# Attention of a decoder step: two decode steps share one score bank, one maximum, one exponential and one turn, and a list scheduler orders the stage

**Profiler page.** The page is one execution under the profiler, slowest core; times in us unless marked ns, Lnnn a source line. Parts: engine busy times, 40 slices in busy tenths (PEclk is TensorE's granted clock), DMA queues, the critical chain, the costliest instruction groups (busy, mean ns, idle before and its releaser), DMA issues. The chain is left out here.

```text
span 3296.6 us, 54852 instructions
## 1 busy us (share of the span) xinstructions
PE 2911.4 (88%) x17753; PEld 1487.4 (45%) x17753; DVE 1371.1 (42%) x2711; ACT 974.8 (30%) x2230; POOL 443.8 (13%) x780
## 2 busy tenths in 40 slices
PE   4999999987899999999997899739999999999940
PEld 1444444445566666666665455423333333333310
DVE  2333333325667877878876455550000000000019
ACT  0222222224456656666664011100111111111114
POOL 0000000002333322222221010000000000000015
PEclk7999999998899999999998999859999999999975
DMA  8322211109999888776764654229999576665659
GB/s 275 117 97 94 75 46 41 45 29 311 323 318 312 294 268 289 243 254 225 243 204 146 191 187 150 75 88 327 330 325 359 198 251 224 223 227 176 222 194 348
DMA packets 278810, 687.82 MB, mean 209 GB/s; under 512 B 29135, under 2 KB 30415, under 8 KB 278471
## 3 DMA queue, kind: packets, MB, share of 16 engines
q1 hardware_dynamic: 208414, 455.13, 41.4%
q0 software_dynamic: 64656, 219.07, 18.6%
q10 hardware_dynamic: 5528, 11.02, 0.9%
HBM read 604.22 MB, written 80.90 MB: 208 GB/s over the span
## 5 line engine op out<-in xcount | busy, mean ns | idle before, releaser
L472 PE MATMUL z<-w_in_sb,hT 128*128 128x512 f32 (+1 forms) x1360 | 600.2, 595 | 0.6 <-ACT hT L519 0.6
L472 PEld LDWEIGHTS z<-w_in_sb,hT 128*128 128x128 f32 (+1 forms) x1360 | 248.8, 187 | 303.5 <-issue 303.3
L938 POOL DMA_DIRECT2D v_ring<-cache_v x512 | 277.2, 541 | 769.7 <-issue 766.7
L1015 PE MATMUL ps_turned<-ident,k_ring 128*128 128x128 f32 x2048 | 305.6, 288 | 12.9 <-DVE kTs L1212 12.9
L1971 PE MATMUL e_gu<-wg,xT 128*64 128x512 f32 x1312 | 294.4, 602 | 16.5 <-DMA wg<-w_exp_gate 16.4
L1015 PEld LDWEIGHTS ps_turned<-ident,k_ring 128*128 128x128 f32 x2048 | 231.0, 145 | 167.7 <-issue 142.1
L1999 PE MATMUL e_y<-wd,ehT 128*64 128x512 f32 x1312 | 292.4, 598 | 13.7 <-DMA wd<-w_exp_down 13.7
L1113 ACT ACTIVATE kTs<-ps_turned 128x512 f32<-128x512 f32 x384 | 224.8, 599 | 244.0 <-PE ps_turned L1015 240.5
L1971 PE MATMUL e_gu<-wu,xT 128*64 128x512 f32 x1312 | 290.2, 595 | 6.1 <-DMA wu<-w_exp_up 6.1
L2042 DVE TENSOR_TENSOR hh<-e_gu,sg 128x512 f32<-128x512 f32 x41 | 28.4, 692 | 580.4 <-PE e_gu L1971 580.4
L1139 ACT ACTIVATE p_probs<-p_scores,neg_chunk_max 128x512 f32<-128x512 f32 (+3 forms) x320 | 196.8, 625 | 46.8 <-DVE neg_chunk_max L1256 46.6
(11 more groups left out here) (318 smaller groups left out, 3459.5 us busy)
## 6 DMA issues: line engine op xcount, KB each, us to landing
v_ring<-cache_v POOLq DMA_DIRECT2D x512, 256.0 KB, 4.5
k_ring<-cache_k SPq DMA_DIRECT2D x512, 256.0 KB, 4.3
wg<-w_exp_gate SPq DMA_DIRECT2D x33, 2048.0 KB, 9.9
wu<-w_exp_up SPq DMA_DIRECT2D x33, 2048.0 KB, 11.5
wd<-w_exp_down SPq DMA_DIRECT2D x33, 2048.0 KB, 9.4
scratch_y<-y SPq DMA_DIRECT2D x41, 512.0 KB, 9.1
V<-w_ada SPq DMA_DIRECT2D x10, 2048.0 KB, 8.0
w_in_sb<-w_in SPq DMA_DIRECT2D x5, 2048.0 KB, 18.5
```

The costliest lines, as they stand in the source:

```text
L472: last = pe.matmul(z[0:R, c, :], hT[:, k, 0:R], w[:, k, c * 512:(c + 1) * 512], start=(k == 0), stop=(k == KD - 1))
L938: eng.dma_start(ring[:, u, j, :], cache[0, ds(page, 1)].rearrange(layout)).then_inc(arrived[u], 16)
L1015: last = pe.transpose(turned("turn_k", n, h)[:, j * P:(j + 1) * P], k_ring[:, n % K_RING, j, h * P:(h + 1) * P], ident[:])
```

**Old kernel.**

| | us |
|---|---|
| median of three runs | 3295.75 |
| the profiled execution | 3298.65 |
| its span, first to last instruction | 3296.6 |
| attention: stream of steps and heads on PE | 757.1 to 1784.1 |
| PE busy over the span | 2911.4 (88%) |
| DVE, ACT, POOL busy over the span | 1371.1, 974.8, 443.8 |

**Computes.**

```python
def diff_attn_sample(q, k_new, v_new, k_past, v_past, lam):
    s_past = jnp.einsum('bqhmd,bkhmd->bhmqk', q, k_past, preferred_element_type=jnp.float32) * scale
    s_new = jnp.einsum('bqhmd,bkhmd->bhmqk', q, k_new, preferred_element_type=jnp.float32) * scale
    s_new = jnp.where(causal, s_new, NEG)
    p = jax.nn.softmax(jnp.concatenate([s_past, s_new], axis=-1), axis=-1)
    a = (p[:, :, 0] - lam * p[:, :, 1]).astype(v_new.dtype)
    return (jnp.einsum('bhqk,bkhe->bqhe', a[..., :n_past], v_past)
            + jnp.einsum('bhqk,bkhe->bqhe', a[..., n_past:], v_new))
```

**Modification.** Two steps of a sequence become a pair m (64 pairs). `score` of the second step adds to the same bank: its queries stand 16 columns further in `q_all`, so that rows 32h to 32h + 15 belong to the first step and 32h + 16 to 32h + 31 to the second, each getting zeros from the other step's matmul. One `maximum`, one `exps` and one `turn_p` serve the pair. `keep_p` writes two tiles, each with the other step's columns left at zero, and the two `times_v` add up in one bank; `keep_o` follows the second. The weighing keeps rows of the two halves apart: `sum` only scales the first part and adds up the sums, a new piece `add` adds one pair's product to `o_all`, and at the end of the stage one matmul swaps the two halves' maxima and sums, and a short chain on DVE and ACT brings them to one scale.

`attention_order` is new: `attention_pieces` lists every piece with its engine, a cost, a due time and the pieces it waits for; a list scheduler then takes, for the engine that can start soonest, the piece with the least due time (a change of the array's shape on PE adds to it), keeps an account of the three banks and of the landing of loads, and sorts the pieces by start. The due times of heads grow with the number of key blocks (`blocks` and `begun`).

```diff
-STEP_AT = (
-    (((0.17, 0.19, 0.42, 0.95), 0.12, 2.25, 0.1, 0.82, 0.76, 1.35, 4.9, 0.02),
...
+TILED = {"score": 1, "times_v": 1, "p_score": 2}
+AHEAD = {"turn_k": -1.01, "keep_k": -2.16, "score": 0.18, "maximum": 0.13, "exps": 0.74, "turn_p": 0.51,
...
+    blocks = [g // H + 1 + HEAD_WEIGHT for g in range(NT * H)]
+    begun = [sum(blocks[:g]) / sum(blocks) * 2 * PAIRS for g in range(NT * H + 1)]
...
+    for n in range(2 * PAIRS):
+        j = n // 2
+        for h in range(H):
+            piece(("turn_k", n, h), n, ("load_k", n))
+            piece(("keep_k", n, h), n, ("turn_k", n, h), ("score", n - 2))
+        kept = [("keep_k", n, h) for h in range(H)]
+        piece(("score", n), n, *kept, ("exps", j - 1) if n % 2 == 0 else ("score", n - 1))
+        piece(("times_v", n), n, ("keep_p", j), ("load_v", n), ("keep_o", j - 1) if n % 2 == 0 else ("times_v", n - 1))
...
+            soonest = min(s[0] for s in starts)
+
+            def rank(s):
+                switch = SWITCH if e == "PE" and TILED.get(s[1][0], 0) != tiling else 0
+                return pieces[s[1]][2] + switch + (s[0] - soonest) * LATE
+            pick = min((s for s in starts if s[0] <= soonest + LOOK[e]), key=rank)
+            if best is None or pick[0] < best[0]:
+                best = (*pick, e)
...
                 def score(n):
+                    second = n % 2
                     for h in range(H):
                         wait_kept(pe, "turn_k", n, h)
-                    waited(pe, e_done, n)
+                    if not second:
+                        waited(pe, e_done, n // 2)
                     for h in range(H):
-                        last = pe.matmul(ps_s[32 * h:32 * h + 32, :], q_all[:, n // STEPS, h, :], kTs[:, n % 2, h, :],
-                                         start=True, stop=True, skip_group_check=True)
+                        last = pe.matmul(ps_s[32 * h:32 * h + 32, :], q_cols(n // STEPS, h, second), kTs[:, n % 2, h, :],
+                                         start=(second == 0), stop=(second == 1), skip_group_check=True)
...
+                def times_v(n):
+                    m, second = n // 2, n % 2
+                    if not second:
+                        wait_kept(pe, "turn_p", m)
+                        waited(pe, o_kept, m)
                     pe.wait_ge(v_in[n % V_RING], 16 * PS * (n // V_RING + 1))
...
+                def keep_p(m):
+                    waited(dve, pv_done, 2 * (m - 1))
+                    wait_turned(dve, "turn_p", m)
+                    for second in range(2):
+                        mine = slice(2 * DQ * second, 2 * DQ * (second + 1))
+                        ins = v.tensor_copy(pT[:, m % 2, second].rearrange("p j (h c) -> p (j h) c", h=H)[:, :, mine],
+                                            turned("turn_p", m).rearrange("p (g c) -> p g c", c=32)[:, :, mine])
+                    ins.then_inc(bank(bank_kept, "turn_p", m), 1)
...
+                def add_pair(m):
+                    b, k = m // PPS, m % PPS
+                    waited(dve, added, m)
+                    dve.wait_ge(o_kept, m + 1)
+                    v.scalar_tensor_tensor(out=o_all[:, b, :], in0=o_steps[:, k, :], scalar=wt[:, b % 2, k:k + 1],
+                                           in1=o_all[:, b, :], op0=ALU.mult, op1=ALU.add).then_inc(added, 1)
...
+                pe.matmul(ps_o[:, 0:2 * DB], swap, both[:].rearrange("p a b -> p (a b)"), start=True, stop=True).then_inc(swapped, 1)
+                pe.wait_ge(scaled, 1)
```

More of the change, by code:

```diff
@@ L693, in constants @@
     for b in range(DB):
-        for r in row[used]:
+        for r in row:
             pick[r, b, r // 32, DQ * b + rq[r]] = 1
@@ L714, in constants @@
     }
-STEP_AT = (
[8 rows of a table removed]
-)
-HEAD_AT = (
[4 rows of a table removed]
-)
-def attention_order():
[L737 to L749, removed]
-            if n + 1 + K_RING < steps:
-                put(t + turn[H - 1] + 0.01, "load_k", n + 1 + K_RING)
-        if 0 <= n < steps:
-            put(t + score, "score", n)
-            put(t + score + top, "maximum", n)
-            put(t + score + exps, "exps", n)
-        if n >= 1:
-            put(t + p_turn, "turn_p", n - 1)
-            put(t + p_turn + p_keep, "keep_p", n - 1)
-            put(t + values, "times_v", n - 1)
-            put(t + values + o_keep, "keep_o", n - 1)
-            if n % STEPS == 0:
-                for k, what in enumerate(("gap", "weigh", "sum")):
-                    put(t + values + o_keep + 0.05 * (k + 1), what, n // STEPS - 1)
-    for g in range(heads):
-        i, h = g // H, g % H
-        C, t = i // 4 + 1, 10.0 * g
-        first, spread, top, exps, gap, rows, mixed, apart, turn, keep, values, o_keep = HEAD_AT[C - 1]
-        if h == 0 and i >= 2:
-            put(t - 16.0, "load_q", i)
-        for c in range(C):
-            ts = t - 10 + first + 10.0 * c / C * spread
-            put(ts, "p_score", g, c)
-            put(ts + top, "p_maximum", g, c)
-            put(ts + top + exps, "p_exps", g, c)
-            tc = t + mixed + apart * c
-            put(tc, "combine", g, c)
-            put(tc + turn, "turn_a", g, c)
-            put(tc + turn + keep, "keep_a", g, c)
-        put(ts + top + gap, "p_gap", g)
-        put(ts + top + max(gap, exps) + 0.05, "p_weigh", g)
-        put(t + min(rows, mixed - 0.01), "p_rows", g)
-        tv = tc + turn + keep + values
-        put(tv, "p_values", g)
-        put(tv + o_keep, "p_keep_o", g)
-        if h == H - 1:
-            put(tv + o_keep + 0.1, "store_o", i)
-    return [what for _, _, what in sorted(at)]
@@ new lines @@
+PAIRS = DB * STEPS // 2
+PPS = STEPS // 2
+PIECE_COST = {"turn_k": 0.436, "keep_k": (0.72, 0.62), "score": 0.858, "maximum": 0.93, "exps": 0.95, "turn_p": 0.436,
+              "keep_p": 0.82, "times_v": 0.858, "keep_o": 0.3, "gap": 0.8, "weigh": 0.25, "sum": 1.9, "add": 0.38,
+              "p_gap": 0.4, "p_weigh": 0.24, "p_rows": 1.0, "p_keep_o": 0.3}
+PIECE_ENGINE = {"PE": ("turn_k", "score", "turn_p", "times_v", "p_score", "turn_a", "p_values"),
+                "ACT": ("exps", "keep_o", "weigh", "p_exps", "p_weigh", "keep_a", "p_keep_o"),
+                "DVE": ("keep_p", "maximum", "gap", "sum", "add", "p_maximum", "p_gap", "p_rows", "combine")}
@@ L1181, in _ @@
                         p_keep_o(*where)
+                act.wait_ge(apart_ready, 1)
+                nc.scalar.activation(apart[:], apart[:], ACT.Exp).then_inc(apart_exps, 1)
             @block.vector
@@ L1207, in _ @@
                 dve.wait_ge(q_made, 2)
+                dve.wait_ge(pT_zeroed, 1)
                 def keep_k(n, h):
@@ L1292, in _ @@
                     elif what == "sum":
-                        sum_steps(*where)
+                        sum_rows(*where)
+                    elif what == "add":
+                        add_pair(*where)
                     elif what == "p_maximum":
```

296 lines of the change are left out of this document (224 added, 72 removed), and 11 rows, old and new, of tables (HEAD_AT, STEP_AT).

**After the run.** The kernel now needs 1.6% less time.

The changed kernel takes 3239.3 us (median of four runs, 3235.8 to 3241.1) against 3292.1 for the kernel before (3287.8 to 3296.9): ratio 0.984, 95% interval 0.982 to 0.986. It is faster by 53 us where 80 were forecast, inside the range. The profiled execution took 3241.0 us, its span is 3239.4. The stream of steps and heads lasts from 754.6 to 1723.1 us on PE, 968.5 us against 1027.0: 58.5 less, so the gain is there. The windows of the changed kernel, cut at the maxima of steps 0, 16, 32 and so on, answer to the earlier trace rows (the last ends at the last maximum); columns as there.

The account below looks back on a forecast made before the run. The attention stage was taken as bound first by cache loads, then by PE. From 3298.65 us profiled, minus 79 (stage) and 3 (end) gave 3217; with the median 2.9 lower, 3215 was said, range 3150 to 3270.

Parts of the forecast that it names:

- PE's work: Attention stage on PE: work from start-to-start prices falls by 47 us to 858 us, with 64 fewer turns of probabilities.
- The efficiency of 0.905: Attention stage: PE's work over stream length, taken from the old fourth row and neighbours; 858 / 0.905 = 948 us for 1027.
- the spread: Prompt heads redistributed over the eight sequences, so PE work per eighth is 97 to 119 us, near the transfers' 105 to 110.
- Rival (3): V loads: pages come late for products side by side; under 18 us at 9.2 us trips, slower case median 3310; chance 0.05.
- The signs: Stage: nearly equal eighths (112 to 130 us), each over 260 GB/s; first eighth longer, seventh shorter by 20 us or more.
- DVE and ACT "nothing of their own": Attention stage: DVE falls by about 84 us and ACT loses 64 exponentials and evictions, but neither was the limit; no gain.
- The tail: Between last product with V and final selection: PE's wait falls from 7.95 to about 5 us, minus 3.
- Rival (1): Attention stage: the waits go too, PE at 0.97 of its work, 885 us; median 3151; chance 0.15.
- Rival (1b): Attention stage: the loads alone are the limit, 271 MB at 325 GB/s, 834 us; median 3100; chance 0.02.
- Rival (2): PE in the stage: the granted clock falls to 0.91, 948 to 1010 us; median 3276; chance 0.08.
- Rival (4): List scheduler: planner's costs are off and packing too tight; efficiency 0.84, as in the second row, 1021 us; chance 0.06.
- The transfers of an eighth: Attention stage: each eighth's transfers stay about 34 to 36 MB, 105 to 110 us at 325 GB/s.

Follow-up runs that it names:

- Pairs alone: The changed kernel with its pairs, but ordered by the fixed grid of the kernel before instead of the list scheduler; 3232.9 us.
- swap_first: The changed kernel with the swap and final selection matrices loaded on SP before the last store of the prompt's outputs; 3229.1 us.
- best_plan_numbers_swap: The list of plan_knows_pool, with V's page numbers read before the slot wait and the swap matrix loaded first; 3187.3 us.
- plan_knows_pool: The changed kernel with the planner's account of K and V loads given a serial issue queue, so the list differs; 3200.0 us.
- page numbers ahead: POOL reads a step's four V page numbers before waiting for the slot; 3211.2 us on the changed kernel, 3294.0 us on the kernel before.
- v_in_one_transfer: The changed kernel with a step's four V pages loaded as one 1 MB transfer from fixed cache places, without the page table; 3189.3 us.

**Why the prediction was right, and where its sizes were off.**

The direction and the range held; the likeliest time was 24 us too low. By its steps:

- **PE's work** was the sure term: 858 us forecast, 858 by the changed kernel's own starts. A score directly before a product costs 0.88 where 0.86 was taken, a product before a score 0.90 for 0.87 (medians of 29 and 31). A row of each (this score is one of the shorter ones, 0.85), and of the prompt scores apart as forecast:

```profile
1549.23 0.92 PE L1178 MATMUL p_scores<-kT,q_tile 64*128 64x384 f32 x4
...
1550.66 1.08 PE L1166 MATMUL ps_o<-v_ring,pT 128*32 128x128 f32 x32
1551.56 1.04 PE L1147 MATMUL ps_s<-kTs,q_all 128*32 128x512 f32 x8
1552.41 1.06 PE L1166 MATMUL ps_o<-v_ring,pT 128*32 128x128 f32 x32
...
1554.86 1.13 PE L1178 MATMUL p_scores<-kT,q_tile 64*128 64x512 f32 x4
```

- **The efficiency of 0.905** is the mis-sized term: 858 / 968.5 is 0.886, a stream of 968 for 948. It is two errors of opposite sign, and that they nearly cancel is luck: pairs on the old grid, without the spread that the 0.905 was argued from, have the same efficiency (874 / 965.6) and the same time. The list and the spread make the stage better than its old fourth row, 0.94 with V in time, where pairs on the old grid with V in time reach 0.91 (874 / 959); and V is not in time. Rival (3) named the place (products side by side, pages 1.15 us apart) and had the list of short distances; its price, "under 18 us" at a trip of 9.2, was taken for two steps that each have POOL to themselves. Where a pair frees both slots, the second step's four issues wait for the first's, and the trip is up to 15.4 us. The measured cost is 43 us of waits, 50 us of time. The right sum was in reach: by the prediction's own reckoning, in which three steps of 1.15 and 4.5 to land are 8 us, eight pages in a row are 12.6 us; and the trip of the kernel before was already 9.7 us in the median, over the 9.2 allowed.
- **The signs.** The seventh sequence became 27 us shorter, as said; the first did not become longer (99.1 us for 98.4), since its transfers had left PE idle and more work found room there. Only three of the eight windows lie within 112 to 130 us, the others run from 99 to 139 (before from 98 to 152), and two moved 258 GB/s, just under 260.
- **DVE and ACT "nothing of their own"** was wrong, as far as the runs tell. Pairs alone shorten the stream by 61 us with 28 us less PE work; PE's three largest waits for ACT and DVE, 39 us before, are some 6 there (all that are listed under these two: 50, of which 6 end with a landing of V, and 12). That lighter engines are the cause, and not the places on the grid, was argued, not shown. DVE's busy time over the stream fell from 776 to 667 us, 109 for the 84 forecast: a copy of 256 elements takes 0.42 where 0.43 was taken, but two in a row overlap and cost 0.38 each (7 us in all), and the eight multiplications of 2.29 us before the large reductions (L1243, 18 us), which go too, stood in no term.
- **The tail**: minus 3 forecast, plus 0.9 measured. The chain was sized rightly (from the swap product to the selection 4.05 us here and 3.84 in swap_first); the step that failed is the load of the swap matrix, a DMA that the step issues and that the sum left out. It stands on SP behind the last store.
- **Rival (1)**, the waits go too, 3151: not with this list. With V in time the kernel reaches 3187 at an efficiency of 0.94, not 0.97. **Rival (1b)**, loads alone: with V in time it moves 299 GB/s, PE still the longer. **Rival (2)**: the granted clock over the stream rose from 0.96 to 0.98 although runs of transposes grew from 17 to 25, and in best_plan_numbers_swap, with runs of up to 28, it is 1.00 (2.4 GHz) from 767.5 us to the end of the stream. The Trainium skill (TensorE: Matmul & The Clock Gate, Part 4: PE-mode transpose) says that transposes don't count as work for the clock gate in the same way; no run here shows a cost of it in runs of this length. **Rival (4)**, the planner's costs are off: true of one, the account of V's loads, which the plan_knows_pool run mended for 39 us. Its efficiency of 0.84 is not that of the second row, which is 0.79 (89 of 113 us): by that row the stream would have been 1086 us and the kernel slower.
- **The transfers of an eighth** are 28 to 37 MB by the earlier trace rows (32 in the first, 28 in the last), not about 34 to 36; no term of the sum hangs on it.

**What to carry to other kernels.**

A list that frees two buffers together asks one queue for two refills at once: price the second by the whole burst of issues, not by the median trip of one. Give a planner the issue queue as an engine with its own time, since a tighter order brings out waits that a looser one hid, and an edit that is worth nothing in the old kernel (page numbers ahead) can be worth 28 us in the new. To share out a gain between two edits, run the square of them: either row alone would have said that the list, or V's loads, didn't matter.

**What the runs showed of the hardware.**

Four loads whose page numbers are already in registers are issued 0.58 us apart (2.29 us for four) for 1.14 with a register load between them; the last then lands 6.1 us after its issue for 5.1. Clock and waits go together: with waits for V of 43, 21.5, 7.6 and 0 us the granted clock over the stream (a mean of 2.4 and 1.2 GHz, as shares of 2.4) was 0.978, 0.989, 0.995 and 0.993, and in the wait shown above it fell from 1.00 to 0.50 while PE stood idle. That fits a stream that got 53 us shorter for 42 us of waits (v_in_one_transfer).
